# Hybrid decoder block with 32 experts: the down pieces issued on ScalarE's queue, gate and up on SyncE's

**Profile.** One profiled execution on the slowest core, in us unless ns is written; L12 is line 12 of the kernel. 1 busy time (PEld: TensorE's weight loads), 2 busy tenths in 40 slices (PEclk: granted clock), 3 DMA queues, 4 the chain that ended last, 5 costly groups with the idle time before them and its releaser, 6 DMA issues.

```text
span 1316.1 us, 15429 instructions
## 1 busy us (share of the span) xinstructions
PE 1208.6 (92%) x5844; PEld 630.8 (48%) x5844; DVE 479.5 (36%) x830; ACT 268.3 (20%) x488; POOL 74.4 (6%) x79
## 2 busy tenths in 40 slices
PE   7999999999999999898998899898998899898995
PEld 6899888888763333333333333333333333333332
DVE  6986355464622222232222222232222222232224
ACT  5756455434220000000000000000000000000003
POOL 3320000000000000000000000000000000000001
PEclk9999999999988999999999999999999999999998
DMA  8423633654678999999999999999999999999994
GB/s 278 145 84 90 124 109 128 239 209 185 262 307 349 410 429 428 429 429 428 428 428 430 429 428 428 429 429 428 429 427 430 429 428 428 428 430 428 428 421 184
DMA packets 64315, 454.28 MB, mean 345 GB/s; under 512 B 5627, under 2 KB 26396, under 8 KB 38812
## 3 DMA queue, kind: packets, MB, share of 16 engines
q1 hardware_dynamic: 63132, 452.88, 84.3%
q10 hardware_dynamic: 1152, 0.98, 0.2%
HBM read 451.35 MB, written 2.49 MB: 345 GB/s over the span
## 4 chain that ended last, share of the span: by engine, by line
PE 51%; DMA 42%; ACT 3%; DVE 2%; issue 1%; SPq 1%; DVEq 0%; ACTq 0%
DMA ring_mem<-in_w_up 41%; PE psum L1635 19%; PE psum L1325 6%; PE psum L1658 3%; PE psum L1523 2%; PE psum L1525 2%; PE psum L1524 2%; PE psum L1480 2%; PE psum L1636 1%; PE psum L1598 1%; PE psum L1320 1%; PE psum L1679 1%; DMA ring_mem<-in_w_in 1%; SPq L392 1%; ACT ring_mem L627 1%
## 5 line engine op out<-in xcount | busy, mean ns | idle before, releaser
L1635 PE MATMUL psum<-ring_mem,arena 128*64 128x512 f32 x976 | 446.2, 612 | 58.2 <-DMA ring_mem<-in_w_up 58.2
L1636 PE MATMUL psum<-ring_mem,arena 128*64 128x512 f32 x976 | 447.2, 614 | 0.0
L1635 PEld LDWEIGHTS psum<-ring_mem,arena 128*64 128x64 f32 x976 | 134.4, 141 | 344.0 <-issue 344.0
L1658 PE MATMUL psum<-ring_mem,arena 128*64 128x512 f32 x992 | 234.8, 629 | 0.5 <-DVE arena L1252 0.5
L1232 DVE SCALAR_TENSOR_TENSOR arena<-psum,arena 64x512 f32<-64x512 f32 x32 | 24.2, 756 | 468.4 <-ACT arena L761 468.4
L1238 DVE TENSOR_TENSOR arena<-psum,arena 128x512 f32<-128x512 f32 x248 | 151.2, 681 | 10.0 <-PE psum L1671 9.0
L1658 PEld LDWEIGHTS psum<-ring_mem,arena 128*64 128x64 f32 x992 | 72.0, 145 | 148.5 <-issue 147.8
L1636 PEld LDWEIGHTS psum<-ring_mem,arena 128*64 128x64 f32 x976 | 134.6, 141 | 0.0
L761 ACT ACTIVATE arena<-psum,arena 64x512 f32<-64x512 f32 x32 | 21.9, 684 | 479.8 <-PE psum L1636 465.9
L1246 DVE TENSOR_TENSOR y_lo<-psum,y_hi 128x512 fp32r<-128x512 f32 x64 | 41.3, 686 | 187.5 <-ACT y_hi L768 182.3
L1325 PE MATMUL psum<-arena,ring_mem 128*128 128x256 f32 x448 | 99.4, 381 | 0.0
(11 more groups left out here) (340 smaller groups left out, 1073.1 us busy)
## 6 DMA issues: line engine op xcount, KB each, us to landing
ring_mem<-in_w_down SPq DMA_DIRECT2D x64, 2048.0 KB, 18.2
ring_mem<-in_w_gate SPq DMA_DIRECT2D x61, 2048.0 KB, 16.1
ring_mem<-in_w_up SPq DMA_DIRECT2D x61, 2048.0 KB, 20.4
ring_mem<-in_w_in SPq DMA_DIRECT2D x8, 2048.0 KB, 9.3
ring_mem<-in_w_out SPq DMA_DIRECT2D x8, 2048.0 KB, 8.6
arena<-in_x SPq DMA_DIRECT2D x4, 1024.0 KB, 6.1
ring_mem<-in_w_glu SPq DMA_DIRECT2D x2, 2048.0 KB, 7.7
ring_mem<-in_w_gate SPq DMA_DIRECT2D x4, 1024.0 KB, 15.9
```

What stands on the lines that cost most here:

```text
L1635: g = mm(psum[0:64, 0, :], rows[:, 8 * half + c, :], wg[:, c, :], start=st, stop=sp_)
L1636: u = mm(psum[64:128, 0, :], rows[:, 8 * half + c, :], wu[:, c, :], start=st, stop=sp_)
L1658: last = mm(psum[64 * (n % 2):64 * (n % 2) + 64, 2 + n // 2, :], hid[:, 2 * half + c, :], w[:, c, 512 * n:512 * n + 512], start=(half == 0 ...
```

**Starting point.**

| | before |
|---|---|
| median of 3 runs | 1317.56 us |
| profiled execution, its own time | 1318.02 us |
| its span | 1316.1 us |
| TensorE busy | 1208.6 us (92% of the span) |
| ScalarE busy | 268.3 us (20%) |
| moved in all | 454.28 MB |
| HBM over the span | 345 GB/s |
| chain of waits: TensorE / DMA | 51% / 42% |

**Computes.**

```python
def hierarchical_moe(h, ...):          # 4 groups of 8 experts, D 2048, F 512
    t = h.reshape(256, 2048)
    # expert_w: weight of each token for each expert (top 2 inside the best group, else 0)
    for g in range(N_EXPERT_GROUPS):
        gate = jnp.einsum('td,edf->tef', t, w_gate[g])
        up = jnp.einsum('td,edf->tef', t, w_up[g])
        hid = (jax.nn.silu(gate) * up) * wgt          # wgt from expert_w
        out = out + jnp.einsum('tef,efd->td', hid, w_down[g])
    return out
# x = x + W_out(...); x = x + hierarchical_moe(rmsnorm(x)); return rmsnorm(x) * g_final
```

**Change tried.** SyncE no longer issues the down pieces of experts 1 to 31. ScalarE issues both down pieces of the next expert on its own queue, in its program order right behind the two roundings of `y_hi`, so without a wait of its own: it has waited for both down pieces to be consumed before the roundings. SyncE keeps gate and up, the down pieces of expert 0, and those of blocks beyond the 32nd, of which there are none with these inputs.

```diff
@@ SyncE
-            for k in range(GATE_B, RING):
+            for k in (GATE_B, UP_B):
                 refill(1, 1, k)
...
             with sp.Fori(1, NE - 3) as i:
-                for k in range(GATE_B, RING):
+                for k in (GATE_B, UP_B):
                     refill(i, i + 1, k, first=1)
                 for k in (GATE_A, UP_A):
                     refill(i, i + 2, k, first=2)
-            for k in range(GATE_B, RING):
+            for k in (GATE_B, UP_B):
                 refill(LAST - 1, LAST - 1, k)
...
-            for h in range(2):
-                sp.wait_ge(consumed, NPRE + RING * (LAST - 1) + DOWN_A + h + 1)
-                sp.dma_start(slot3(ring_of(DOWN_A + h), 4), a["w_down"]...[LAST, :, :, 1024 * h:1024 * h + 1024]
-                             ).then_inc(landed[ring_of(DOWN_A + h)], 16)
@@ ScalarE
+            def next_down(e, first):
+                for k in (DOWN_A, DOWN_B):
+                    sc.dma_start(slot3(ring_of(k), 2), expert_source(k, e, first)).then_inc(landed[ring_of(k)], 16)
+
             silu(0, row_scales[0:64, 0, 0:1])
             hidden_and_rows(0)
+            next_down(1, 0)
-            with sc.Fori(1, LAST) as e:
+            with sc.Fori(1, LAST - 1) as e:
                 silu(e, scale_at[0:64, bass.ds(e, 1)])
                 hidden_and_rows(e)
+                next_down(e, 1)
+            silu(LAST - 1, scale_at[0:64, LAST - 1:LAST])
+            hidden_and_rows(LAST - 1)
+            for h in range(2):
+                sc.dma_start(slot3(ring_of(DOWN_A + h), 4), a["w_down"]...[LAST, :, :, 1024 * h:1024 * h + 1024]
+                             ).then_inc(landed[ring_of(DOWN_A + h)], 16)
             silu(LAST, scale_at[0:64, LAST:LAST + 1])
```

More of the change, by code:

```diff
@@ L427, in _ @@
                     sp.dma_start(dst, a[name].rearrange("e (p c) f -> e p c f", p=P)[LAST, :, 4 * q:4 * q + 4, :]).then_inc(landed[ring_of(q)], 16)
-            for h in range(2):
-                sp.wait_ge(consumed, NPRE + RING * (LAST - 1) + DOWN_A + h + 1)
-                sp.dma_start(slot3(ring_of(DOWN_A + h), 4), a["w_down"].rearrange("e (p c) d -> e p c d", p=P)[LAST, :, :, 1024 * h:1024 * h + 1024]
-                             ).then_inc(landed[ring_of(DOWN_A + h)], 16)
             sp.wait_ge(routed, 1)
@@ L771, in _ @@
             sc.wait_ge(zeroed, 2)
+            def next_down(e, first):
+                for k in (DOWN_A, DOWN_B):
+                    sc.dma_start(slot3(ring_of(k), 2), expert_source(k, e, first)).then_inc(landed[ring_of(k)], 16)
             silu(0, row_scales[0:64, 0, 0:1])
             hidden_and_rows(0)
+            next_down(1, 0)
             scale_at = row_scales.rearrange("p m n -> p (m n)")
-            with sc.Fori(1, LAST) as e:
+            with sc.Fori(1, LAST - 1) as e:
                 silu(e, scale_at[0:64, bass.ds(e, 1)])
                 hidden_and_rows(e)
+                next_down(e, 1)
+            silu(LAST - 1, scale_at[0:64, LAST - 1:LAST])
+            hidden_and_rows(LAST - 1)
+            for h in range(2):
+                sc.dma_start(slot3(ring_of(DOWN_A + h), 4), a["w_down"].rearrange("e (p c) d -> e p c d", p=P)[LAST, :, :, 1024 * h:1024 * h + 1024]
+                             ).then_inc(landed[ring_of(DOWN_A + h)], 16)
             silu(LAST, scale_at[0:64, LAST:LAST + 1])
```

**Effect.** New time over old: 1.0044, so close to no change.

| | before | after |
|---|---|---|
| median, 6 runs each | 1316.47 us | 1322.68 us |
| lowest to highest | 1315.92 to 1318.44 | 1317.88 to 1323.31 |
| ratio | | 1.0044, 95% interval 1.0024 to 1.0064 |
| profiled execution, its own time | 1318.02 us | 1322.77 us |
| its span | 1316.1 us | 1320.8 us |

By the ratio the change costs 0.44%, 5.8 us; the interval gives 3.2 to 8.4 us.

What follows compares the result with a forecast made beforehand. The prediction took the transfers, full at 428 GB/s in the expert stage, to bound the kernel. It summed 1317.6 + 4.4 (early idle) + 3.7 (late last up piece) to about 1325.5 us, range 1317.5 to 1331.

Steps and rivals of the forecast that it cites:

- The transfers are the limit, and sharing is paid once.: Expert stage: DMA engines full at 428 GB/s from about 430 us; the sharing delay is paid once, not per expert.
- The engines idle 4.4 us more: Early expert stage: down pieces come at about 432.2 instead of 427.86, so engines idle 4.4 us more, never regained.
- It lands about 3.7 us later.: Last up piece, its work sharing engines at half rate for 7 to 9 us, lands about 3.7 us later.
- the cycle of an expert: Expert stage: six 2 MB pieces take 29.4 us per expert; TensorE waits 1 to 2 us for the last up piece.
- the idle term: Early expert stage: engines idle 4.4 us more because the down pieces are issued later.
- the sharing term: End of kernel: last up piece lands about 3.7 us later than in one queue, shifting TensorE's chain.
- The forecast total: Whole kernel: the 4.4 us and 3.7 us added to 1317.6, giving about 1325.5 us.
- The strongest way to the other side: Over the 900 us stage, two queues keep engines 1% fuller, outweighing both costs: about 1316 us; no separate chance given.

**Why the prediction was right, and where its sum was not.**

The prediction said slower, 1325.5 us (1317.5 to 1331), from two costs: 4.4 us of idle transfers early, and 3.7 us by which the last up piece lands later, paid once. Measured were 1322.68 us, +5.8 (3.2 to 8.4).

**The main cause.** The down pieces sit on a queue of their own, and the engines serve both queues at once. Gate and up pieces issued earlier are held back; the last up piece of expert 30, the last but one, lands late, and TensorE's chain of work behind it ends the kernel that much later. Moving the down pieces of the last two experts alone to ScalarE's queue cost 6.5 us (4.1 to 8.8). There the last up piece of expert 30 landed 24.95 us after its issue; with all pieces on SyncE's queue and the down pieces issued just as late it was 20.05 us, and that kernel cost 1.7 us (0.3 to 3.0). With two queues, the down pieces issued at their old places and nothing idle early, the cost was 8.3 us (6.1 to 10.5). With the last two experts alone put back on one queue, and 29 still on two, the loss was 3.0 us (1.4 to 4.6); this last one overlaps with the 5.8 us of the whole change.

**"The transfers are the limit, and sharing is paid once."** Right, as far as the runs can tell. Between 700 and 1000 us the transfers ran at 428 GB/s with a share of 1.01 before and after. TensorE's waits for up pieces from 450 to 1250 us even fell in sum, 56.5 to 51.5 us, while the longest grew from 2.7 to 7.1 us. A wait in mid-stage is slack of TensorE under full transfers; only the last one shifts the end. With 29 experts on two queues and the end on one, the 3.0 us lost are about the 2.9 us that the transfers idled early. The Trainium skill, "DMA: Bandwidth & Descriptors", section "Issuing engines are not separate DMA queues", says that transfers from ScalarE and SyncE end on the same 16 engines and interleave, and that a second issuer saves only the time of issuing. By that rule the change had no bandwidth to win, and the traces agree: 428 GB/s with either.

**"The engines idle 4.4 us more" early.** This term was too large: the transfers idled 1.5 us more in the profiled execution of the change (their share between 429 and 436 us fell from 0.96 to 0.75), and 2.9 us where TensorE came to the place at its old clock. The prediction made two slips here. It took the issue to stand behind the end of the roundings, 4.35 us after the first down piece was issued before, so at 432.2 us. In the traces the issue comes 0.15 us after the start of the first rounding: at 430.09 us, 2.2 us later than before, and at 431.32 us, 3.5 us later, in the kernel that differs from the change only in the last two experts. The 1.2 us between these two are chance, for the two kernels are the same program there: from 423 to 426 us TensorE's clock was granted at 1.00 in the one execution, and at 0.54 in the other, as in that of the kernel before (0.55). And it took the pieces issued at 417.5 to be through at 427.3 us; an issue 4.5 us later than before on one queue, at 432.33 us, lost the transfers only 2.9 us, so they had work for longer than that. With this late issue alone the kernel took 1.7 us more (0.3 to 3.0).

**"It lands about 3.7 us later."** The mechanism held; the size is not steady. In the profiled execution of the change the second half of gate and up of expert 30, which waits for the last up piece, started 3.16 us later. Of these 2.0 are accounted for otherwise (1.5 by the idle transfers, and 0.46 by which this execution was late before the gap), and some 1.2 us are left for sharing. With the last two experts alone moved it was 4.9 us: 6.36 us later than before, less 1.46 us by which that execution was late one expert earlier. The prediction took the cycle of an expert as settled at 29.4 us with nearly the same wait in each. With two queues the waits are unlike: from 642.87 us on, in a round of 147 us or five experts, TensorE waited 5.83, 3.15 and 0.44 us, and then 5.83 again. Our reading is that a late up piece makes TensorE late, so that the next down pieces are issued late and meet a shorter queue, and that what the end pays depends on where in this round the last experts fall. The spread of the runs, 1317.88 to 1323.31 us, is in keeping with that; it wasn't tried alone. The share, too, was not half: from 1251 to 1261 us the down queue got 55% in the change and 62% with the last two experts alone moved. The Trainium skill, "DMA: Bandwidth & Descriptors", section "Queues, rings and completion order", has each engine go in turn between the queues by packets. If the packets that the profile counts are these, the traces agree in part: 159 packets against 154 in the change, but 176 against 136 in the other. In both the packets of the down queue carried more bytes on average (14.7 against 12.2 KB, and 15.1 against 12.0).

**What the sum had not.** TensorE's clock. In the half behind the last up piece the granted clock had a mean of 0.80 instead of 1.00, and it took 1.6 us more; with the last two experts alone moved it was 0.77 and 1.9 us. The idle time in front was 3.1 and 6.7 us, where it had been 1.7. But its length alone does not decide: with the two queues at the old places of issue an idle time of 2.2 us was followed by 0.81, and the kernel with the last two experts put back kept the full clock in mid-stage after 2.9 us more than once. So the account of the profiled pair is 2.0 late transfers (of which 0.5 chance) + 1.2 sharing + 1.6 clock = 4.8 us, against 4.74 at the last operation of VectorE. The forecast total, 8.1, came near the measured 5.8 in part by luck: in this pair the idle term was too large by 2.9 (4.4 against 1.5), the sharing term by 2.5, and 1.6 of the clock and 0.5 of chance were left out.

**The strongest way to the other side**, two queues that keep the engines fuller, did not come: they were full before.

**What to carry to other kernels.**

Where transfers already fill their engines, one queue that is issued in the order of use is a schedule; a second queue takes that order away and adds no bandwidth. Look at what is issued last and used last: here a transfer that landed late in mid-stage was absorbed, and in the last two rounds it moved the end. So a change of queues is to be costed at the first piece that the last chain of compute waits for, and if two queues are wanted for another reason, the last rounds can stay on one: here that kernel lost 3.0 us (1.4 to 4.6), about what its early gap explains.

**What the runs showed of the hardware.**

- A transfer that stands in ScalarE's program behind two roundings was issued 0.15 us after the first of them had started (430.09 against 429.94), and did not wait for their end. A transfer in SyncE's program that waits only for the second down piece to be consumed stood just as far behind the start of the first rounding (432.33 against 432.18).
- Two queues did not share evenly: 62% to 38% of the engines from 1251 to 1261 us, with the larger part for the queue whose transfers were issued later, when the last two experts alone were moved; in the change it was 55% to 44%.
- An idle time of TensorE of 1.7 us before a half of 32 matmuls was followed by a full clock in the kernel before; one of 3.1 us in the change by a mean of 0.80, one of 6.7 us, with the last two experts alone moved, by 0.77, and the half took 7.0, 8.65 and 8.95 us. In other kernels of this case 2.2 us was followed by 0.81, and 2.9 us by the full clock: these are single cases, and no rule comes out of them.
- With transfers full at 428 GB/s before and after, 4 transfers of 2 MB moved to a second queue near the end cost 6.5 us (4.1 to 8.8).
